# Norm weights transposed before x and read in place, zero matmuls while TensorE waits, and output rows made and stored by column quarters

### What does this kernel compute?

```python
def rmsnorm(x, g):
    xf = x.astype(jnp.float32)
    y = xf * lax.rsqrt(jnp.mean(xf * xf, axis=-1, keepdims=True) + EPS)
    return (y * g.astype(jnp.float32)).astype(x.dtype)

def swiglu(x, w1, w3, w2):
    return (jax.nn.silu(x @ w1) * (x @ w3)) @ w2

def decoder_layer(x, attend, retain, ...):
    x = x + 0.5 * swiglu(rmsnorm(x, g_ffn1), w1_ffn1, w3_ffn1, w2_ffn1)
    h = rmsnorm(x, g_mix)
    z = h @ w_in
    ...
    merged = jax.nn.sigmoid(gate_a) * (oa @ w_pa) + jax.nn.sigmoid(gate_r) * (o_r @ w_pr)
    x = x + merged @ w_o
    x = x + 0.5 * swiglu(rmsnorm(x, g_ffn2), w1_ffn2, w3_ffn2, w2_ffn2)
    return x, ka, va, s_new
```

### What does the change do?

Beginning: the norm weights are transposed first, into the unused part of PSUM bank 7, and x after them. The tile `gain` is gone: `gain(layer, at)` is a column of `gains`. Each copy of a quarter of x counts up `x_done` itself, and the `x_add` of the last quarter is left out in the first layer. TensorE multiplies a tile of zeros 22 times (128x128 by 128x512) before x and the norm weights have arrived, and 14 times after the transposes.

Finish: `rows_out(i)` transposes a quarter of the columns of `xT` to rows (6 transposes), ScalarE copies the prompt's rows and VectorE the samples', and SyncE stores them with two DMAs. Quarters 0 to 2 are done inside the last down projection, each before the third slab of the next quarter; quarter 3 comes after the last slab. The rows are put in the tile `kv`, not in `stage`.

The diff, cut; the lines left out replace a column of `gain` by one of `gains` or declare semaphores.

```diff
@@ -175,7 +175,6 @@
         gains = sb("gains", [P, DEPTH * GL])
-        gain = sb("gain", [P, GL])
         gain_rows = sb("gain_rows", [DEPTH * GL, P])
@@ -190,6 +189,7 @@
         hid_hi, hid_lo = arena[:, 0:FC], arena[:, FC:2 * FC]
+        spare = arena[:, 44:47, :].rearrange("p c t -> p (c t)")[:, 0:5 * P]
         base = nc.sbuf_base - ZN * T * 4
@@ -208,6 +208,7 @@
         stage = over("stage", [P, 3, D_MODEL], F32, 0)
+        y_rows = kv[:, :, :, :].rearrange("p s j n -> p (s j n)")[:, 0:3 * D_MODEL].rearrange("p (t d) -> p t d", t=3)
         k_tok = o_all[:, :, :, :].rearrange("p a c t -> p (a c t)")[:, 0:1536].rearrange("p (t n) -> p t n", t=3)
@@ -231,6 +232,12 @@
         prob_p = [over(f"prob_p{n}", [P, 4, 384], F32, (ZQR * chunk, TOK * chunk + 6144)[n]) for n in range(2)]
+
+        def gain(layer, at):
+
+            row, n = next((row, n) for row, n in G_PARTS if row <= at < row + n)
+            col = DEPTH * row + layer * n + at - row
+            return gains[:, col:col + 1]
         def cst(name, lo=0, hi=None):
...
@@ -398,6 +404,13 @@
                 down_slabs(1, DOWN2)
+            for i in range(DP):
+                cols = slice(i * CW, (i + 1) * CW)
+                sp.wait_ge(y_act.sem, i + 1)
+                sp.dma_start(y_prompt[0, :, cols].rearrange("(t p) d -> p t d", p=P), y_rows[:, 0:2, cols]).then_inc(y_stored.sem, 16)
+                sp.wait_ge(y_dve.sem, i + 1)
+                sp.dma_start(y_sample.rearrange("b s d -> (b s) d")[:, cols], y_rows[0:TS, 2, cols]).then_inc(y_stored.sem, 16)
+            sp.wait_ge(y_stored.sem, 16 * 2 * DP)
             for s in range(2):
@@ -446,13 +459,6 @@
             pool.wait_ge(kv_stored.sem, kv_stored.after(DEPTH - 1, 4))
-            pool.wait_ge(last_act.sem, 3)
-            pool.wait_ge(last_dve.sem, 3)
-            pool.dma_start(y_prompt[0].rearrange("(t p) d -> p t d", p=P), stage[:, 0:2, :]).then_inc(y_stored.sem, 16)
-            pool.dma_start(y_sample.rearrange("b s d -> (b s) d"), stage[0:TS, 2, :]).then_inc(y_stored.sem, 16)
-            pool.wait_ge(y_stored.sem, 32)
-
-
         @block.scalar
@@ -467,6 +473,11 @@
             act.dma_start(const[:, n_first:], consts[:, n_first:]).then_inc(consts_loaded.sem, 16)
+            def rows_out(i):
+
+                act.wait_ge(y_tr.sem, i + 1)
+                act.activation(y_rows[:, 0:2, i * CW:(i + 1) * CW], ps[:, 2 * (i % 2), :].rearrange("p (t d) -> p t d", t=2), ACT.Copy).then_inc(y_act.sem, 1)
+
             for layer in range(DEPTH):
...
@@ -525,6 +536,8 @@
                         hi_slab(first_down + 3 * i + 2, 7)
+                        if f == 1 and layer == DEPTH - 1:
+                            rows_out(i - 1)
                     if rms_next:
@@ -534,7 +547,7 @@
                 hi_slab(UP1)
-                act.wait_ge(gain_done.sem, layer + 1)
+                act.wait_ge(gains_done.sem, 1)
                 for i in range(DP - 1):
@@ -720,10 +733,7 @@
                 ffn(1, 2, UP2, DOWN2, None)
-            act.wait_ge(last_tr.sem, 1)
-            for t in range(3):
-                rows = P if t < 2 else TS
-                act.activation(stage[0:rows, t, 0:512], ps[0:rows, 2 * t, :], ACT.Copy).then_inc(last_act.sem, 1)
+            rows_out(DP - 1)
         @block.tensor
@@ -735,17 +745,40 @@
                 return pe.matmul(out, w, xl, start=False, stop=stop)
+            def keep_awake(bank, times):
+
+                for _ in range(times):
+                    pe.matmul(ps[:, bank, :], spare[:, 0:P], spare[:, P:5 * P], start=True, stop=True)
+
+            pe.wait_ge(warm_set.sem, 1)
+            keep_awake(6, 22)
             pe.wait_ge(x_loaded.sem, 16 * 3)
+            pe.wait_ge(gains_loaded.sem, 16 * 9)
+            pe.transpose(ps[:, 7, T:T + DEPTH * GL], gain_rows[:, :], ident[0:DEPTH * GL, 0:DEPTH * GL]).then_inc(first_tr.sem, 1)
             for c in range(KC):
+                if c == KC - 1:
+                    pe.wait_ge(gains_done.sem, 1)
                 for t in range(3):
                     rows = P if t < 2 else TS
                     last = pe.transpose(ps[:, c, t * P:t * P + rows], stage[0:rows, t, c * P:(c + 1) * P], ident[0:rows, 0:rows])
                 if c % 2:
                     last.then_inc(first_tr.sem, 1)
-            pe.wait_ge(gains_loaded.sem, 16 * 9)
-            pe.wait_ge(first_read.sem, 1)
-            pe.transpose(ps[:, 0, 0:DEPTH * GL], gain_rows[:, :], ident[0:DEPTH * GL, 0:DEPTH * GL]).then_inc(first_tr.sem, 1)
-            pe.wait_ge(gains_done.sem, 1)
+            pe.wait_ge(x_done.sem, x_done.after(0, 1 - DP))
+            keep_awake(1, 14)
+            pe.wait_ge(x_done.sem, x_done.after(0, 0))
+
+            def rows_out(i):
+
+                pe.wait_ge(x_done.sem, x_done.after(DEPTH, i + 1 - DP))
+                if i > 1:
+                    pe.wait_ge(y_act.sem, i - 1)
+                    pe.wait_ge(y_dve.sem, i - 1)
+                for t in range(3):
+                    rows = P if t < 2 else TS
+                    for c in range(2):
+                        col = (t % 2) * CW + c * P
+                        last = pe.transpose(ps[0:rows, 2 * (i % 2) + t // 2, col:col + P], xT[:, 2 * i + c, t * P:t * P + rows], ident)
+                last.then_inc(y_tr.sem, 1)
             for layer in range(DEPTH):
@@ -804,6 +837,8 @@
                         k0, k1 = F_PARTS[n % 3]
+                        if n % 3 == 2 and n > 2 and f == 1 and layer == DEPTH - 1:
+                            rows_out(n // 3 - 1)
                         if n % 3 == 0:
@@ -1164,12 +1199,7 @@
                 ffn(1, 2, UP2, DOWN2)
-            pe.wait_ge(x_done.sem, x_done.after(DEPTH, 0))
-            for t in range(3):
-                rows = P if t < 2 else TS
-                for c in range(KC):
-                    last = pe.transpose(ps[0:rows, 2 * t + c // 4, (c % 4) * P:(c % 4 + 1) * P], xT[:, c, t * P:t * P + rows], ident)
-            last.then_inc(last_tr.sem, 1)
+            rows_out(DP - 1)
         @block.vector
@@ -1182,24 +1212,21 @@
             dve.sem_inc(proj_read.sem, 2)
+            dve.memset(spare.bitcast(F32), 0.0).then_inc(warm_set.sem, 1)
             dve.memset(q_blocks[:, :, :, :], 0.0).then_inc(zeroed.sem, 1)
             dve.memset(small[:, :, :], 0.0).then_inc(zeroed.sem, 1)
             dve.wait_ge(zeroed.sem, 2)
+            dve.wait_ge(first_tr.sem, 1)
+            dve.tensor_copy(gains[:, :], ps[:, 7, T:T + DEPTH * GL]).then_inc(gains_done.sem, 1)
+            dve.wait_ge(gains_done.sem, 1)
             for i in range(DP):
-                dve.wait_ge(first_tr.sem, i + 1)
-                last = dve.tensor_copy(xT[:, 2 * i:2 * i + 2, :], ps[:, 2 * i:2 * i + 2, 0:T])
-                if i == 0:
-                    last.then_inc(first_read.sem, 1)
-                elif i == DP - 1:
-                    last.then_inc(first_read.sem, 1)
-
-            dve.wait_ge(first_read.sem, 2)
-            dve.memset(ps[:, 6:8, 0:T], 0.0).then_inc(first_read.sem, 1)
-            dve.wait_ge(first_read.sem, 3)
-            dve.sem_inc(x_done.sem, DP - 1)
-            dve.wait_ge(first_tr.sem, DP + 1)
-            dve.tensor_copy(gains[:, :], ps[:, 0, 0:DEPTH * GL]).then_inc(gains_done.sem, 1)
-            dve.wait_ge(gains_done.sem, 1)
+                dve.wait_ge(first_tr.sem, i + 2)
+                dve.tensor_copy(xT[:, 2 * i:2 * i + 2, :], ps[:, 2 * i:2 * i + 2, 0:T]).then_inc(x_done.sem, 1)
+
+            def rows_out(i):
+
+                dve.wait_ge(y_tr.sem, i + 1)
+                dve.tensor_copy(y_rows[0:TS, 2, i * CW:(i + 1) * CW], ps[0:TS, 2 * (i % 2) + 1, 0:CW]).then_inc(y_dve.sem, 1)
             for layer in range(DEPTH):
@@ -1230,7 +1257,7 @@
                     for c in (2 * i, 2 * i + 1):
-                        last = dve.scalar_tensor_tensor(h_lo[:, c, :], xT[:, c, :], gain[:, g0 + c:g0 + c + 1],
+                        last = dve.scalar_tensor_tensor(h_lo[:, c, :], xT[:, c, :], gain(layer, g0 + c),
                                                         h_hi[:, c, :].bitcast(F32), ALU.mult, ALU.subtract)
@@ -1298,16 +1327,13 @@
                         rms_add(r + 1, DP - 1)
-                for row, n in G_PARTS:
-                    last = dve.tensor_copy(gain[:, row:row + n], gains[:, ds(layer * n + DEPTH * row, n)])
-                last.then_inc(gain_done.sem, 1)
                 lo_slab(UP1)
-                dve.wait_ge(gain_done.sem, layer + 1)
                 for i in range(DP - 1):
                     rms(0, i, G_FFN1)
                     rms_add(0, i)
-                x_add(DP - 1, 0, 6, 0.5, layer)
+                if layer:
+                    x_add(DP - 1, 0, 6, 0.5, layer)
                 rms(0, DP - 1, G_FFN1)
...
@@ -1637,10 +1663,7 @@
             dve.scalar_tensor_tensor(xT[:, KC - 2:KC, :], ps[:, 6:8, 0:T], 0.5, xT[:, KC - 2:KC, :], ALU.mult, ALU.add).then_inc(x_done.sem, 1)
-            dve.wait_ge(last_tr.sem, 1)
-            for t in range(3):
```

(14 more changed lines are left out.)

### What did one profiled run look like?

The page is one execution under the profiler, slowest core; times in us unless marked ns, Lnnn a source line. Parts: engine busy times, 40 slices in busy tenths (PEclk is TensorE's granted clock), DMA queues, the critical chain, the costliest instruction groups (busy, mean ns, idle before and its releaser), DMA issues.

```text
span 1557.2 us, 28660 instructions
## 1 busy us (share of the span) xinstructions
PE 1511.1 (97%) x11845; PEld 1429.9 (92%) x11845; DVE 841.5 (54%) x958; ACT 660.1 (42%) x686; POOL 145.0 (9%) x271
## 2 busy tenths in 40 slices
PE   6999999999999999999999999999999999999995
PEld 5999999998777999999999999999987789999995
DVE  5555445456337665554365554454653467655541
ACT  4444336334216454443354443453441544544331
POOL 1000000333223000000000000013332300000000
PEclk9999999999889999999999999999999999999998
DMA  7555454786776545555555545457877636455450
GB/s 254 166 167 168 153 177 139 226 267 229 249 220 221 179 153 162 162 162 165 160 162 162 162 155 173 159 174 240 273 255 256 218 99 203 158 166 162 152 171 32
DMA packets 239953, 284.65 MB, mean 183 GB/s; under 512 B 7985, under 2 KB 222193, under 8 KB 239857
## 3 DMA queue, kind: packets, MB, share of 16 engines
q1 hardware_dynamic: 217840, 211.30, 42.6%
q0 software_dynamic: 21536, 70.67, 13.8%
q10 hardware_dynamic: 480, 1.33, 0.2%
HBM read 275.01 MB, written 8.26 MB: 182 GB/s over the span
## 4 chain that ended last, share of the span: by engine, by line
PE 87%; ACT 4%; DVE 4%; DMA 2%; issue 2%; POOLq 0%; POOL 0%; DVEq 0%; ACTq 0%
PE ps L733 25%; PE ps L735 24%; PE ps L734 24%; PE ps L864 3%; PE ps L874 2%; PE ps L947 2%; ACT w_hi L477 2%; DVE w_lo L1217 1%; PE ps L1001 1%; PE ps L985 1%; DMA attn_s<-in_state_ret 1%; PE ps L854 1%; DMA kv<-in_cache_v 0%; DMA kv<-in_cache_k 0%; PE ps L742 0%
## 5 line engine op out<-in xcount | busy, mean ns | idle before, releaser
L733 PE MATMUL ps<-h_hi,w_hi 128*128 128x288 f32 x2112 | 641.6, 304 | 9.1 <-DVE h_lo L1233 6.2
L734 PE MATMUL ps<-h_hi,w_lo 128*128 128x288 f32 x2112 | 627.2, 297 | 0.0
L735 PE MATMUL ps<-h_lo,w_hi 128*128 128x288 f32 x2112 | 625.4, 296 | 0.0
L1217 DVE TENSOR_TENSOR w_lo<-raw,w_hi 128x2048 fp32r<-128x2048 f32 (+2 forms) x204 | 441.8, 2166 | 283.5 <-ACT w_hi L477 283.4
L477 ACT ACTIVATE w_hi<-raw 128x2048 fp32r<-128x2048 f32 (+2 forms) x204 | 369.8, 1813 | 392.0 <-PE ps L735 389.3
L733 PEld LDWEIGHTS ps<-h_hi,w_hi 128*128 128x128 f32 x2112 | 400.1, 189 | 33.2 <-issue 27.5
L734 PEld LDWEIGHTS ps<-h_hi,w_lo 128*128 128x128 f32 x2112 | 401.1, 190 | 0.6
L735 PEld LDWEIGHTS ps<-h_lo,w_hi 128*128 128x128 f32 x2112 | 401.6, 190 | 0.0
L733 PE MATMUL ps<-arena,w_hi 128*128 128x288 f32 x704 | 208.1, 296 | 0.0
L734 PE MATMUL ps<-arena,w_lo 128*128 128x288 f32 x704 | 207.7, 295 | 0.0
L735 PE MATMUL ps<-arena,w_hi 128*128 128x288 f32 x704 | 207.2, 294 | 0.0
(11 more groups left out here) (201 smaller groups left out, 1383.3 us busy)
## 6 DMA issues: line engine op xcount, KB each, us to landing
raw<-in_w_ffn SPq DMA_DIRECT2D x104, 1024.0 KB, 5.3
raw<-in_w_in SPq DMA_DIRECT2D x44, 1024.0 KB, 6.1
kv<-in_cache_k POOLq DMA_DIRECT2D x128, 256.0 KB, 3.8
kv<-in_cache_v POOLq DMA_DIRECT2D x128, 256.0 KB, 4.3
raw<-in_w_ffn SPq DMA_DIRECT2D x32, 896.0 KB, 4.7
raw<-in_w_o SPq DMA_DIRECT2D x8, 1024.0 KB, 5.2
attn_s<-in_state_ret SPq DMA_DIRECT2D x8, 512.0 KB, 9.7
out<-attn_s SPq DMA_DIRECT2D x8, 512.0 KB, 3.2
```

The source lines that it names most:

```text
L733: pe.matmul(out, w, x, start=start, stop=False)
L734: pe.matmul(out, wl, x, start=False, stop=False)
L735: return pe.matmul(out, w, xl, start=False, stop=stop)
L1217: dve.tensor_tensor(w_lo[:, at, 0:n], raw[:, at, 0:n], w_hi[:, k % 2, 0:n].bitcast(F32), ALU.subtract)\
```

### What were the times without the change?

| | before |
|---|---|
| median of 3 runs | 1561.3 us (1547.52 to 1566.74) |
| the profiled execution | 1558.84 us |
| its span | 1557.2 us |
| mean granted TensorE clock | 0.985 |
| TensorE busy (matmuls) | 1511.1 us, 97% |
| VectorE busy | 841.5 us, 54% |
| ScalarE busy | 660.1 us, 42% |
| mean DMA rate | 183 GB/s |
| share of TensorE in the chain that ended last | 87% |

### What was predicted before the run?

TensorE, busy 97% of the span, was taken to bound almost all of the kernel. Saving 4.5 us at the beginning and 2.8 at the finish, 7.3, plus some tenths made 7.5 to 8 us: 1553 us, range 1544 to 1563.

### What happened to the run time?

Run time went down by 1.1%.

| | before | after |
|---|---|---|
| median (20 runs each, taken together) | 1554.45 us (1544.9 to 1576.47) | 1540.72 us (1526.35 to 1549.87) |
| the profiled execution | 1558.84 us | 1541.01 us |
| its span | 1557.2 us | 1539.3 us |
| its mean granted clock | 0.985 | 0.988 |

After over before is 0.9893, with a 95% interval of 0.9871 to 0.9915: 1.07% faster, or 16.6 us (13.2 to 20.1). The two medians of the table alone differ by 13.7 us, which is inside the interval.

A forecast was written before the change was run, and what follows sets the result against it.

The forecast's parts named there:

- the finish's sum: End of the kernel, first row transpose to landing of the last store: 10.0 us before, 7.2 us after, 2.8 us saved.
- the 18 transposes moved forward: Finish: 18 of the 24 row transposes move in front of the last matmuls, 2.1 us still on TensorE's path.
- The beginning: Start of the kernel, up to TensorE's restart at the second slab: from 29.21 us to near 24.7 us, 4.5 us saved.
- the landing of the norm weights: Beginning: the gains arrive at about 10.9 us, and with the change x is transposed only then.
- the addition of zeros: Beginning: x's last quarter no longer waits on it, which held back the second slab's split until the restart at 29.21 us.
- the zeros keep the fast pace: Beginning: if zero matmuls have brought TensorE to its fast pace, the transposes of x end near 13.8 us.
- The norm weights read in place: Second layer: its gain copies fall away, saving some tenths of a us.
- The chances: Whole kernel: faster by over 2% 0.02, within 2% 0.96, slower 0.02.

### Why was the prediction wrong?

**The main cause is GpSimd at the end, and the prediction left it out.** The change gained 16.6 us (13.2 to 20.1), twice the forecast. In the kernel before, GpSimd issues the last stores and so is the last engine to finish; the span then runs on for 8.5 us after the data has landed, with nothing under way. In the kernel after, SyncE issues them, GpSimd had finished 300 us earlier, and the span ends 0.4 us after the landing. Three runs show that it is GpSimd being last: with the unchanged whole-row stores moved to SyncE the time from the last addition to the end fell from 19.7 to 10.6 us; with GpSimd made to wait for these same SyncE stores, issuing nothing, it rose to 18.5 us; with the change's small quarter stores given to GpSimd it was 14.5 us instead of 5.1. With the drops of the clock taken out by a fit over the mean granted clock of 77 executions, the times of whole executions say the same: 8.4 us gained by the first, nothing by the second, and 10.1 us lost by the third. Why GpSimd needs 8 us to close no run here shows.

**The step that failed** was the finish's sum: it counted from the first row transpose to the landing of the store, 10.0 us before and 7.2 us after, and took the landing for the end of the span. The counted part was not far off. Before, the store landed 1548.7 - 1538.33 = 10.3 us behind the first transpose. After, the last store landed 1538.9 - 1534.97 = 3.9 us behind it, and the 18 transposes moved forward made the last down projection 2.0 us longer (forecast 2.1): 5.9 us together. So the counted part gave 4.4 us instead of 2.8, mostly because SyncE's last store landed in 2.0 us and not in 3.2. The uncounted part gave 8.1 us (8.5 - 0.4). It could have been seen: the forecast's own rows put the landing at 1543.73 + 4.6 = 1548.3 us, and the span was 1557.2 us.

**The beginning was overrated.** Forecast were 4.5 us; the trace after the change shows 1.3 us, and two other kernels with the same beginning show none (32.62 and 32.63 us against 32.51 before). Right were the landing of the norm weights (TensorE's wait for them ended at 11.04 us, forecast 10.9) and that the addition of zeros would no longer hold up the second slab's split: the two slabs now follow each other without a gap. But TensorE began the second slab near 28.0 us, where 24.7 us was forecast and 29.2 us was measured before. Wrong was that the zeros keep the fast pace. The 22 zeros ended at 9.7 us, TensorE then waited 1.4 us for the norm weights and did light work, and during the transposes the granted clock fell to 0.50. They took 5.56 us instead of 2.84. Most of the 14 zeros behind them ran at the slow pace too, until 21.77 us, and the first slab could not start before, though its first quarter of `h_lo` was written near 20.5 us. Where the clock falls differs by run, and with it the gain.

TensorE's granted clock had two levels in these traces, 1.00 and 0.50; what a window shows between them is a window in which it changed. That agrees with the Trainium skill, page "TensorE: Matmul & The Clock Gate", section "What's actually happening", which has two states, 2.4 GHz for a busy TensorE and 1.2 GHz for an idle one.

The zeros are worth having all the same. Without any, the sums of squares behind the first slab start at 34.41 us, 1.8 to 3.2 us later than in the three traces with them and 1.9 us later than before the change, because x now waits for the norm weights.

**The norm weights read in place** were said to save some tenths in the second layer through the copies left out. No wait of TensorE at the second layer's start shows it. But the removed tile moved all tiles behind it by 136 bytes (34 columns of 4), and the projections that read these tiles became shorter: the first down projection 76.21 us instead of 76.72, and 76.72 again with a tile of that size put back. Over four down projections (0.5 us each) and two output projections (0.25 us each) that is about 2.5 us, which the forecast did not have.

The sum of the traced difference: 14.5 us at the end, less 2.0 us of transposes moved into the last stage, 1.3 at the beginning, 2.5 by addresses and 1.7 by fewer drops of the clock make 18.0 us; the spans differ by 17.9.

The chances were placed rightly, within 2% at 0.96. The range of 1544 to 1563 us was missed for two reasons. The gain was larger by the silent end, and the forecast started from 1561.3 us, the median of three executions, where twenty have 1554.45 us: 6.9 us of the 12.3 between 1553 and 1540.7 us are that.

### What carries over to other kernels?

Compare the end of the span with the landing of the last transfer before costing a finish. If a gap of 8 us stands there and GpSimd is the engine that ended last, let another engine issue and wait for the last stores: here that alone, five lines moved, shortened the tail by 9.1 us, more than the cutting into quarters brought (5.5 us more, for 2.0 us of transposes moved forward). Zeros ahead of a wait can end too early or too late: the 22 ended 1.4 us before the norm weights came and the clock fell behind them, and the 14 ended about 1 us after the first slab's operands were there.

### What did the runs show of the hardware?

- GpSimd as the last engine to finish: 8.3 to 9.0 us from landing to the end of the span in four kernels, also where it only waited; 0.4 us in four kernels where it had finished early.
- Matmuls with the same shapes and counts became 0.7% faster in a down projection (76.72 to 76.21 us) when their tiles, `arena` among them, moved by 136 bytes, and as slow as before when they were moved back. Why the address matters no run here shows.
- At the beginning the clock column reads 1.00 in the kernel before while the same transposes take 0.29 us instead of 0.12; the column shows the half clock only later (0.50 behind the zeros). The mean granted clock of two kernels is then not comparable: after the change 3.4 us of clock are lost in the column before 40 us, before the change none, though its transposes were slow. The silent end counts too: there the column reads 0.50, which makes 5.5 us of loss before the change and none after.
- Drops of the clock in the attention stages cost between 5.1 and 24.0 us in the eight profiled executions, and that spread is wider than any effect told of here. Milestones in the traces, or the mean clock of every execution with the ends taken out, separate what the totals can't.
